# Storing the high and low parts of the weights interleaved word by word

## The edit

The two buffers of high and the two of low parts of the plain units become two buffers with a last dimension of two: high parts are the even words, low parts the odd words. Of the two sets of weights of the pair products, set 0 is stored in the same way; its working array `WS[0]`, which lay where blocks 3 to 6 of the low parts were, now lies in the odd words of those blocks. Set 1 and the weights `KW` of the last units stay as they were. The bytes of memory used, the instructions and their order, and the semaphores are unchanged; the access patterns of those tiles have a step of two words.

```diff
-        whi = [place(f"whi{s}", [KR, P], w, FR) for s in range(2)]
-        wlo = [place(f"wlo{s}", [KR, P], w, FR) for s in range(2)]
+        WHL = [place(f"whl{s}", [KR, P, 2], w, FR) for s in range(2)]
+        whi = [WHL[s][:, :, :, 0] for s in range(2)]
+        wlo = [WHL[s][:, :, :, 1] for s in range(2)]
...
-            WH[b] = place(f"WH{b}", [7, 4 * P], w, FR)
-            WL[b] = place(f"WL{b}", [7, 4 * P], w, FR)
-            WS[b] = at(f"WS{b}", [4, 4 * P], w[0] - 4 * 4 * P * 4)
+            if b == 1:
+                WH[b] = place(f"WH{b}", [7, 4 * P], w, FR)
+                WL[b] = place(f"WL{b}", [7, 4 * P], w, FR)
+                WS[b] = at(f"WS{b}", [4, 4 * P], w[0] - 4 * 4 * P * 4)
+            else:
+                WHL = place("WHL", [7, 4 * P, 2], w, FR)
+                WH[b] = WHL[:, :, :, 0]
+                WL[b] = WHL[:, :, :, 1]
+                WS[b] = at("WSF", [7, 4 * P, 2], w[0] - 7 * 4 * P * 2 * 4)[:, 3:7, :, 1]
```

## What the kernel has to compute

```python
def swiglu(x, w_gu, w_down):
    gate, up = jnp.split(x @ w_gu, 2, axis=-1)
    return (jax.nn.silu(gate) * up) @ w_down

# per layer
h = h + 0.5 * swiglu(rms_norm(h, norm_ffn1), ffn1_w_gu, ffn1_w_down)
u = rms_norm(h, norm_mix)
m = mixer(u)            # u @ w_in, recurrence over the frames, @ w_out
h = h + m
h = h + 0.5 * swiglu(rms_norm(h, norm_ffn2), ffn2_w_gu, ffn2_w_down)
```

## Baseline

| what | before |
| --- | --- |
| time, median of 3 runs | 2328.21 us (2326.77 to 2328.27) |
| span of the profiled execution | 2325.5 us |
| TensorE matmul, busy | 2294.0 us (99%), 20,579 instructions |
| TensorE weight load, busy | 2266.2 us (97%), 20,579 instructions |
| VectorE, busy | 1720.5 us (74%) |
| ScalarE, busy | 1143.9 us (49%) |
| mean DMA rate | 90 GB/s |
| six-matmul rows of plain units (856 + 664 + 64 + 64 + 59) | 1,707, so 10,242 matmuls |
| pair matmuls (6 x 720 + 3 x 432 + 3 x 144) | 6,048 |

### Profiler output for the unedited kernel

How to read it: one execution, slowest core, us unless ns; L and a number is a source line. 1 busy time by engine, 2 the same in 40 slices (tenths; PEclk the granted TensorE clock), 3 DMA queues, 4 the chain that set the end, 5 groups by cost and what they waited for, 6 DMA issues and landing times.

```text
span 2325.5 us, 49874 instructions
## 1 busy us (share of the span) xinstructions
PE 2294.0 (99%) x20579; PEld 2266.2 (97%) x20579; DVE 1720.5 (74%) x2587; ACT 1143.9 (49%) x1769; POOL 14.4 (1%) x50
## 2 busy tenths in 40 slices
PE   8999999999999999999999999999999999999998
PEld 8999999999999999999999999999999999999998
DVE  7767876788577567677867767876888867767885
ACT  6434444676354545343445434444677756424453
POOL 1000000000000000000000000000000000000000
PEclk9999999999999999999999999999999999999999
DMA  4323333332422223333323323332222223323331
GB/s 149 105 77 103 94 96 86 94 119 74 121 71 63 76 82 93 98 92 106 95 82 98 111 75 103 95 94 84 70 71 68 69 74 91 96 82 102 88 107 57
DMA packets 397773, 209.92 MB, mean 90 GB/s; under 512 B 11679, under 2 KB 393750, under 8 KB 397558
## 3 DMA queue, kind: packets, MB, share of 16 engines
q1 hardware_dynamic: 392166, 203.17, 30.7%
q10 hardware_dynamic: 5392, 3.72, 0.5%
HBM read 201.41 MB, written 5.45 MB: 89 GB/s over the span
## 4 chain that ended last, share of the span: by engine, by line
PE 83%; DVE 7%; ACT 4%; DVEq 3%; issue 1%; ACTq 1%; DMA 0%; SPq 0%
PE PD L2509 8%; PE PM L2619 8%; PE PM L2617 8%; PE PD L2514 8%; PE PM L2618 8%; PE PD L2515 8%; PE PD L2513 7%; PE PD L2510 7%; PE PD L2516 7%; PE PD L2619 3%; PE PD L2617 3%; PE PD L2618 3%; DVE wlo L1488 1%; DVE c_xl L2199 1%; DVE c_xl L2175 1%
## 5 line engine op out<-in xcount | busy, mean ns | idle before, releaser
L653 ACT ACTIVATE whi<-raw 128x1024 fp32r<-128x1024 f32 (+3 forms) x231 | 229.1, 992 | 356.7 <-PE PD L2516 350.8
L1488 DVE TENSOR_TENSOR wlo<-raw,whi 128x1024 fp32r<-128x1024 f32 (+3 forms) x233 | 267.3, 1147 | 69.3 <-ACT whi L653 47.9
L2509 PE MATMUL PD<-XB,whi 128*128 128x288 f32 x856 | 262.8, 307 | 2.2 <-DVE wlo L1488 2.0
L2514 PE MATMUL PD<-XB,whi 128*128 128x288 f32 x856 | 252.8, 295 | 0.0
L2515 PE MATMUL PD<-XB,wlo 128*128 128x288 f32 x856 | 252.0, 294 | 0.0
L2513 PE MATMUL PD<-XB,whi 128*128 128x256 f32 x856 | 241.9, 283 | 0.3 <-DVE XB L1526 0.3
L2510 PE MATMUL PD<-XB,whi 128*128 128x256 f32 x856 | 240.0, 280 | 0.0
L2516 PE MATMUL PD<-XB,wlo 128*128 128x256 f32 x856 | 238.3, 278 | 0.0
L2619 PE MATMUL PM<-XT,WL 128*128 128x272 f32 x720 | 208.3, 289 | 0.0
L2617 PE MATMUL PM<-XT,WH 128*128 128x272 f32 x720 | 207.6, 288 | 0.0
L2619 PE MATMUL PM<-XB,WL 128*128 128x272 f32 x720 | 207.6, 288 | 0.0
(11 more groups left out here) (519 smaller groups left out, 6683.7 us busy)
## 6 DMA issues: line engine op xcount, KB each, us to landing
raw<-in_ffn_w_down SPq DMA_DIRECT2D x64, 512.0 KB, 3.8
V<-in_ffn_w_gu SPq DMA_DIRECT2D x60, 512.0 KB, 3.9
V<-in_ffn_w_gu SPq DMA_DIRECT2D x120, 256.0 KB, 4.5
raw<-in_ab_w_in SPq DMA_DIRECT2D x44, 512.0 KB, 3.9
raw<-in_ffn_w_gu SPq DMA_DIRECT2D x32, 512.0 KB, 3.8
raw<-in_c_w_in SPq DMA_DIRECT2D x32, 512.0 KB, 4.0
raw<-in_ffn_w_down SPq DMA_DIRECT2D x32, 384.0 KB, 3.3
VF<-in_ffn_w_gu SPq DMA_DIRECT2D x12, 512.0 KB, 4.6
```

Of the source, the lines that this page charges most:

```text
L653: A(high_of(ps)[:, 0:k, :], raw[ps % 4][:, 0:k, :], ACT.Copy).then_inc(S["hi_ready"], 1)
L1488: TT(low_of(u)[:, 0:k, :], raw[u % 4][:, 0:k, :], high_of(u)[:, 0:k, :].bitcast(F), ALU.subtract).then_inc(S["lo_ready"], 1)
L2509: mm(front, hi, x[:, 0, r, 0:FRONT], start=first, stop=False)
L2514: mm(front, hi, x[:, 1, r, 0:FRONT], start=False, stop=False)
```

## Measured

The edit cost 0.6% of the run time.

The kernel after the change takes 2342.87 us (median of 3 runs, 2338.88 to 2343.91), against 2328.21 us before: a ratio of 1.006, with a 95% interval of 1.004 to 1.008. It is 14.7 us slower.

The account below looks back on a forecast made before the run. The prediction took TensorE, never idle, as the bound: 13,266 touched matmuls x 10.7 ns = 142 us of extra, of which a little over a third, 55 us, comes off 2,328 us, giving 2,273 us; range 2,195 to 2,365 us.

Parts of the forecast that it names:

- TensorE's spacing sets the end: In plain and pair stretches TensorE is never idle, at 124 ns a matmul, so its matmul spacing decides the time.
- the plain stretch: A 20 us window taken as plain units: 162 matmuls, 124 ns each, with VectorE busy 13.2 us.
- Each matmul costs some 11 ns above its columns, and the layout of the weights can move that: Plain-unit matmuls on TensorE: about 11 to 13 ns above their columns, taken as movable by the weight layout.
- the third way that the prediction named: TensorE's extra is a fixed weight handover: nothing moves, 2,328 us; chance 0.30 for within 0.2%.
- two reads disturbing each other: On TensorE, a weight load starts while the matmul before streams; their reads were taken to cause the extra 11 ns.
- A little over a third of this extra goes away, 55 us off: Over 13,266 touched matmuls the extra totals 142 us; an estimated share of it, 55 us, is saved, giving 2,273 us.
- The way to the other side: Loads touching twice the memory lines disturb the stream twice as long: 10.7 ns more on 13,266 matmuls, 2,470 us; slower: 0.25.
- VectorE's rate stays, and ScalarE has time to spare: Writers at a two-word step: VectorE's low part stays at 1,225 ns; ScalarE's copies wait 266.7 us for TensorE.
- held back part of a gain: In the pair stretch VectorE, busy 17.8 of 20 us, is nearest its limit and keeps some of the saving there.

Follow-up runs that it names:

- a step of four: Against the kernel before, both buffers of the plain units' high and low parts interleaved in one tile, loads taking every fourth word: 3449.46 us, ratio 1.4821.

## Looking back

### Why the prediction was wrong

The main cause of the outcome is TensorE's strided reading of the weights. A load of every second word takes 195.7 ns on average in the place of 188.7 ns. Most of these 7 ns does not show in the distance from one matmul to the next, but 1.33 ns for each matmul of plain units (those that use the weights as they are) and 1.30 ns for each of the changed pair products (set 0 of the combined weight blocks) do: 10,242 x 1.33 ns + 3,024 x 1.30 ns = 17.6 us. TensorE's waits were 3.6 us shorter in the same two profiles, which leaves 14.0 us, against 14.7 us between the medians. With the strided reading alone, in plain units, the kernel took 2335.44 against 2326.95 us, a ratio of 1.0033 (1.0023 to 1.0043); with the strided writing alone the ratio was 1.0007 (0.9997 to 1.0016), no change that can be told.

The prediction took 55 us off the time, to 2,273 us, and the time grew by 14.7 us. That 2342.87 us still lies between its bounds of 2,195 and 2,365 us is owed to their width: no step of its sum leads to that side.

Point by point:

- **TensorE's spacing sets the end: right.** In the two profiles its busy time grew by 14.2 us and the span by 11.7 us, so it waited less than before. Of the two windows from which the prediction took 124 ns a matmul, the one that it called the plain stretch holds 54 plain matmuls among 162 and the other none among 161, so the figure is mostly that of pair products; plain units, at 126.9 ns, are close enough that nothing hung on it.
- **Each matmul costs some 11 ns above its columns, and the layout of the weights can move that: right that it moves.** Had nothing but a fixed handover of the weights been paid, the third way that the prediction named, the time would have stayed at 2,328 us. The distance above the columns went from 11.8 ns (a median row of six of 751 ns against 680 ns of columns) to 12.8 ns at a step of two, and to 121 ns at a step of four. That the first 11.8 ns are two reads disturbing each other was not shown. They are no fixed time that each matmul pays, though: where the granted clock of the kernel before fell to the lower level, a row of six took 1,360 ns, which is its 1,632 columns at 1.2 GHz and nothing above them.
- **A little over a third of this extra goes away, 55 us off: this is the step that failed, in its sign.** No row stood behind it; that the reads disturb each other says nothing about which layout disturbs less. Contiguous words were the better layout: the extra of each matmul, which should have gone down by over a third, went up by about a tenth, and in the place of 55 us less the kernel took 14.7 us more.
- **The way to the other side had the direction and not the rule.** It said that a load over twice the memory disturbs the stream twice as long, 10.7 ns more for each of 13,266 matmuls, 2,470 us. It was 1.3 ns at a step of two, while at a step of four, where four times the memory would have meant some 32 ns more by the same rule, it was 109 ns. The cost does not go in proportion to the memory that a load touches.
- **VectorE's rate stays, and ScalarE has time to spare: right.** VectorE's subtraction went from 1225 to 1227 ns. ScalarE's copy became 9% slower (1055 to 1153 ns), which the prediction had not said, and it did not matter: before and after, ScalarE stands idle 266.7 us ahead of these copies, and TensorE ends about 261 us of that. Whether VectorE would have held back part of a gain was not seen, as there was no gain.

The Trainium skill, on the page "Advanced Engine Details and Errata", section "SBUF Cachelines", says that lines are 16 bytes long and that at least two hits on a line are needed to absorb the latency of the memory. A step of two float32 words gives two hits on a line, a step of four gives one. The traces agree on where the cliff is (mean load records of 189, 196 and 330 ns at steps of one, two and four); two hits were nearly but not wholly enough, by 7 ns of a load and 98 ns of ScalarE's copy. By that rule alone the change would have left the time at 2,328 us.

The Trainium skill, on the page "TensorE: Matmul & The Clock Gate", section "Step-by-step: what each phase is for", says that loading the next weights takes no read bandwidth from the running matmul, as TensorE reads them through another port. The rows at a step of four go with that in so far as the time of a load is not simply added to that of the columns. Rows of six took 1,407 ns at the full granted clock and 1,420 to 1,440 ns where it had fallen to the lower level, although their columns alone went from 680 to 1,360 ns. The streaming matmul is not without effect, though: those of 288 columns have median spacings of 251, 251 and 234 ns, and those of 256 columns 220, 233 and 220 ns, and what makes this difference stays open.

### What to carry to other kernels

Keep the words of a weight load contiguous: two operands interleaved word by word cost TensorE 1.3 ns for each matmul here, and four cost over 100 ns, in a kernel whose end is set by TensorE. To price a layout, look at the mean of the load records first, and at the spacing from start to start second, since only a part of what a load grows by may be paid (1.3 of 7 ns here). Where a cost above the ideal is found, its being movable does not say which way a change moves it; without a row that shows the pattern in question, the chance of a gain should be no larger than that of a loss.

### What the runs showed that was not expected

- The cost is not linear in the step: +1.3 ns for each plain matmul at two words and +109 ns on average at four (2413 us for 10,239 matmuls, 235.7 ns each). ScalarE and VectorE show a cliff at the same place: 1055, 1153 and 2078 ns for ScalarE's copy, and 1225, 1227 and 2047 ns for VectorE's subtraction, which also reads the high parts at that step. Their part was not tried apart from TensorE's reading at a step of four.
- The extra above the columns goes away at the lower clock. These are a window and the starts of two rows of six from the kernel before, and then the same from the kernel with a step of four words:

```profile
583.40:586.70 3.30, 3.30 (x17) 3.30 (x16) 1.69 (x3) 1.22 (x2) 0.00 (x0) 0.50 0.37 111
...
584.28 0.44 PE L2509 MATMUL PD<-YB,whi 128*128 128x288 f32 x1
...
585.64 0.44 PE L2509 MATMUL PD<-YB,whi 128*128 128x288 f32 x1
```

```profile
2851.50:2858.20 6.70, 5.34 (x22) 5.35 (x23) 5.34 (x8) 2.09 (x5) 0.00 (x0) 0.50 0.15 49
...
2854.45 0.46 PE L2510 MATMUL PD<-COB,whl 128*128 128x288 f32 x1
...
2855.87 0.46 PE L2510 MATMUL PD<-COB,whl 128*128 128x288 f32 x1
```

At a granted clock of 0.50 the row of contiguous weights takes 1.36 us, the time of its columns; with the strided reading alone (a step of two) such a row took 1,365 ns. At a step of four it takes 1.42 us, hardly more than the 1.41 us at the full clock. So where the columns take twice as long, no cost of the loads at steps of one and two is left to be seen.

- Long stretches of plain units lock into one of a few rhythms. In the down projections rows of six alternate between 747 and 760 ns before the change (a mean of 753 ns; in one stretch between 742 and 751 ns, a mean of 747 ns), and after it either between 750 and 757 ns (753 ns) or between 765 and 768 ns (766 ns). The same code ran in either rhythm in different feed-forward blocks, and of the 11 full stretches of down projections after the change 5 have the usual mean of before, 753 ns, and 6 are at 766 ns. There the cost of a matmul is a mixture of nothing and some 2 ns. The set of rhythms goes with the reading: stretches of ten rows and more have means close to 747 or 753 ns before and with the strided writing alone, and close to 753, 757 or 766 ns after the change and with the strided reading alone. How busy the other engines are makes no such difference: after the change the rows during which ScalarE was busy for over nine tenths of the time took 758.2 ns on average, and those with under a tenth 759.9 ns; for VectorE it is 758.3 and 760.4 ns. What chooses the rhythm was not tried.
